# Second norm: squares and inverse root kept in PSUM banks instead of SBUF

## The diff under test

For the second norm (`idx` = 1) the squares go to the two halves (banks) of the PSUM tensor `psU`, a ring of two slots, where an SBUF ring of four was used; so a square waits for the add of two squares before, not of four. The root is written over the sums in `psS`, as in the first norm, the reciprocal works there in place, and the scaling reads it from there. The SBUF tiles `sq` and `rstd` are gone. The sum `acc`, `xT` and `xs` stay in SBUF, and no instruction is added or removed.

```diff
-        rstd = sb("rstd", 180, [T])
-        sq = sb("sq", 184, [4, 512])
...
                 if count % 16 >= 4 or idx:
-                    act.wait_ge(s_acc, count - 3)
+                    act.wait_ge(s_acc, count - (1 if idx else 3))
                 if idx:
-                    fn(sq[:, count % 4], xT[:, d, half(t)], ACT.Square).then_inc(s_sq, 1)
+                    fn(psU[:, half(count % 2)], xT[:, d, half(t)], ACT.Square).then_inc(s_sq, 1)
...
             def root(idx, t):
                 act.wait_ge(s_ms, 2 * idx + t + 1)
-                out_ = (rstd if idx else psS)[:, half(t)]
+                out_ = psS[:, half(t)]
                 fn(out_, psS[:, half(t)], ACT.Sqrt, scale=1.0 / D, bias=eps_col).then_inc(s_rt, 1)
...
             def add_square(idx, t, d):
                 count = 16 * idx + 8 * t + d
-                sum_, part = (acc, sq) if idx else (acc0, sq0)
+                sum_, part = (acc, psU[:, half(count % 2)]) if idx else (acc0, sq0[:, count % 4])
                 dve.wait_ge(s_sq, count + 1)
                 if d == 0:
-                    v.tensor_copy(sum_[:, half(t)], part[:, count % 4]).then_inc(s_acc, 1)
+                    v.tensor_copy(sum_[:, half(t)], part).then_inc(s_acc, 1)
                 else:
                     dve.wait_ge(s_acc, count)
-                    v.tensor_tensor(sum_[:, half(t)], sum_[:, half(t)], part[:, count % 4], ALU.add).then_inc(s_acc, 1)
+                    v.tensor_tensor(sum_[:, half(t)], sum_[:, half(t)], part, ALU.add).then_inc(s_acc, 1)
...
                 for u in parts:
-                    cols = (rstd if idx else psS)[:, 512 * t + 256 * u:512 * t + 256 * u + 256]
+                    cols = psS[:, 512 * t + 256 * u:512 * t + 256 * u + 256]
                     v.reciprocal(cols, cols).then_inc(s_rstd, 1)
...
-                v.scalar_tensor_tensor(xs[:, d % 4], xT[:, d, half(t)], scale[:, d:d + 1], rstd[:, half(t)],
+                v.scalar_tensor_tensor(xs[:, d % 4], xT[:, d, half(t)], scale[:, d:d + 1], psS[:, half(t)],
                                        ALU.mult, ALU.mult).then_inc(s_xr, 1)
```

## What the kernel has to compute

```python
def rmsnorm(x, w):
    y = x * lax.rsqrt(jnp.mean(x * x, axis=-1, keepdims=True) + NORM_EPS)
    return y * w

x = x + 0.5 * g1 * swiglu(modulate(rmsnorm(x, norm1_w), sh1, sc1), w_gu, w_down)
h = modulate(rmsnorm(x, norm2_w), sh2, sc2)        # h * (1 + scale) + shift
y = hybrid_mixer(h, ...)                           # begins with h @ w_in
x = x + g2 * y
...                                                # third norm, second feed-forward, final norm
```

## The kernel as it stood

| | |
|---|---|
| time, median of 3 runs | 1655.47 us |
| lowest and highest run | 1651.57 and 1771.11 us |
| the profiled execution: its time, its span on the slowest core | 1648.82 us, 1647.0 us |
| spans of the 8 cores in it | 1637.2 to 1647.0 us |
| mean granted TensorE clock, by core | 0.962 to 0.967 of full |
| TensorE matmul busy | 1488.3 us (90%) |
| VectorE busy | 895.9 us (54%) |
| GpSimd busy | 782.7 us (48%) |
| ScalarE busy | 615.7 us (37%) |
| TensorE's share of the chain that ended last | 75% |

### Its profile

One profiled execution on the slowest core, in us unless ns is written; L12 is line 12 of the kernel. 1 busy time (PEld: TensorE's weight loads), 2 busy tenths in 40 slices (PEclk: granted clock), 3 DMA queues, 4 the chain that ended last, 5 costly groups with the idle time before them and its releaser, 6 DMA issues.

```text
span 1647.0 us, 17427 instructions; the slowest of 8 cores (1637.2 to 1647.0 us)
## 1 busy us (share of the span) xinstructions
PE 1488.3 (90%) x6780; PEld 1202.1 (73%) x6780; DVE 895.9 (54%) x999; ACT 615.7 (37%) x762; POOL 782.7 (48%) x373
## 2 busy tenths in 40 slices
PE   3639999999999799999899999999889989988897
PEld 1328888888887688887678888778777877766675
DVE  5863556665222564237843334455555555767775
ACT  4433333333333321124442233334333424455664
POOL 1776777776675433334442323133223322156696
PEclk9769999999999899999999999999999999989899
DMA  9205666665324733213211110322212211277693
GB/s 295 73 25 158 184 185 189 175 203 178 97 77 133 233 107 103 74 58 87 89 64 51 65 39 26 115 77 78 89 64 77 81 60 64 91 254 270 229 341 129
DMA packets 53537, 205.52 MB, mean 125 GB/s; under 512 B 5968, under 2 KB 7120, under 8 KB 45392
## 3 DMA queue, kind: packets, MB, share of 16 engines
q1 hardware_dynamic: 53456, 204.41, 39.0%
HBM read 191.81 MB, written 12.58 MB: 124 GB/s over the span
## 4 chain that ended last, share of the span: by engine, by line
PE 75%; DVE 10%; ACT 4%; issue 3%; DMA 2%; POOL 1%; ACTq 0%; SPq 0%; DVEq 0%
PE psG L768 11%; PE psG L770 11%; PE psG L769 11%; PE psG L849 8%; PE psG L850 8%; PE psG L851 8%; PE psS L754 3%; DVE act_t L1912 2%; PE psG L1133 2%; DMA hid_raw<-hid_keep 1%; PE psU L1028 1%; PE psU L956 1%; PE psG L1135 1%; PE psG L1134 1%; PE psU L994 1%
## 5 line engine op out<-in xcount | busy, mean ns | idle before, releaser
L2163 POOL TENSOR_TENSOR w_lo<-w_raw,w_hi 128x1024 fp32r<-128x1024 f32 (+1 forms) x68 | 155.8, 2291 | 469.2 <-ACT w_hi L1173 469.2
L849 PE MATMUL psG<-set_hi,w_l 128*128 128x512 f32 x616 | 245.3, 398 | 42.9 <-DVE g0a L1750 29.4
L768 PE MATMUL psG<-h_hi,w_lo 128*128 128x512 f32 x592 | 251.0, 424 | 3.6 <-POOL w_lo L2163 1.7
L2186 POOL TENSOR_TENSOR w_l<-w_x,w_h 128x1024 fp32r<-128x1024 f32 (+1 forms) x88 | 191.9, 2181 | 122.2 <-ACT w_h L1208 122.2
L850 PE MATMUL psG<-set_lo,w_h 128*128 128x512 f32 x616 | 241.5, 392 | 0.0
L851 PE MATMUL psG<-set_hi,w_h 128*128 128x512 f32 x616 | 241.2, 392 | 0.0
L770 PE MATMUL psG<-h_hi,w_hi 128*128 128x512 f32 x592 | 235.5, 398 | 0.0
L769 PE MATMUL psG<-h_lo,w_hi 128*128 128x512 f32 x592 | 235.5, 398 | 0.0
L2243 POOL TENSOR_TENSOR piece_lo<-piece_raw,piece_hi 128x768 fp32r<-128x768 f32 (+1 forms) x53 | 151.4, 2881 | 81.9 <-ACT piece_hi L1448 81.8
L849 PEld LDWEIGHTS psG<-set_hi,w_l 128*128 128x128 f32 x616 | 116.8, 190 | 69.6 <-issue 43.7
L1173 ACT ACTIVATE w_hi<-w_raw 128x1024 fp32r<-128x1024 f32 (+1 forms) x69 | 69.6, 1009 | 249.2 <-PE psG L770 236.8
(11 more groups left out here) (300 smaller groups left out, 2554.3 us busy)
## 6 DMA issues: line engine op xcount, KB each, us to landing
piece_raw<-in_w_pieces SPq DMA_DIRECT2D x51, 1024.0 KB, 7.2
ada<-in_w_ada SPq DMA_DIRECT2D x56, 512.0 KB, 6.6
w_x<-in_w_gu SPq DMA_DIRECT2D x44, 512.0 KB, 7.8
w_raw<-in_w_win SPq DMA_DIRECT2D x37, 512.0 KB, 3.6
side_raw<-in_w_side SPq DMA_DIRECT2D x24, 512.0 KB, 4.2
hid_raw<-hid_keep SPq DMA_DIRECT2D x22, 512.0 KB, 7.0
ada_start<-in_w_ada SPq DMA_DIRECT2D x8, 1024.0 KB, 24.4
w_raw<-in_w_dn SPq DMA_DIRECT2D x16, 512.0 KB, 5.2
```

The costliest lines, as they stand in the source:

```text
L768: mm(out_, w_lo[:, j, k, :], hk[:, half(t)], start=(k == 0), stop=False)
L849: mm(out_, wl[:, k], s_hi[j][:, k], start=first, stop=False, skip_group_check=not opens)
L2163: g.tensor_tensor(w_lo[:, n % 2, 0:kt], w_raw[:, n % 2, 0:kt], w_hi[:, n % 2, 0:kt].bitcast(F32), ALU.subtract).then_inc(w_lo_done, 1)
L2186: g.tensor_tensor(lo, src, hi.bitcast(F32), ALU.subtract).then_inc(s_glo, 1)
```

## Timing with the edit

About level: a run takes 0.36% less time than it did.

| | before | after |
|---|---|---|
| time, median of 16 runs | 1656.62 us | 1649.78 us |
| lowest | 1651.4 us | 1645.68 us |
| ratio, 95% interval | | 0.9964 (0.995 to 0.9979) |
| profiled execution: its time, its span | 1648.82, 1647.0 us | 1646.19, 1644.4 us |
| spans of cores 0 to 3 | 1639.6 to 1644.4 us | 1633.6 to 1637.2 us |

The kernel is 0.36% faster (0.21 to 0.50%), 6.0 us of 1656.62. That answers within 2%, and it is clear of noise. Executions in which a die ran at a lower clock and the time was some per cent longer are in the medians of 16, but are left out of every ratio and mean; three of the experiments have too few others for a ratio, and one of the three (the six short gaps) has none, so that only its trace is read.

The account below looks back on a forecast made before the run. TensorE was taken to bound the kernel nearly everywhere, VectorE setting the pace after 780 us. Regaining 5.4 us of idle time and 1.35 us of slow clock, 6.8 together, takes about 1652 us to 1645 us, range 1637 to 1654.

Parts of the forecast that it names:

- an assumed level of 1652: Whole kernel before the change: fast executions of about 1652 us, from which 7 us off gives 1645 us.
- the mechanism on VectorE: Second norm: with a PSUM operand, two scalings take about 1.5 us, 2.2 less; the last add about 0.7, 2.1 less.
- The path: Second norm, after 780 us: VectorE, busy 17.91 of 20 us, sets the pace while scaling between the half products.
- the sum of the faster operations (11 us): Scalings in four half products and the last add: 11 us saved on VectorE, but the gain is only TensorE's 6.8 us.
- the earlier adds: Adds of squares before the last, second norm: hidden behind TensorE's product, so making them faster gives nothing.
- The ring of two: Squares' PSUM slots, second norm: cost nothing; otherwise each half product costs 2 us more, time 1685 us; slower had chance 0.02.
- the lost time: TensorE in the 20 us after 780 us: busy only 14.58, so 5.4 us of idle time come back.
- The slow clock of 0.73: TensorE, the 5 us after its idle time: granted clock 0.73, costing 1.35 us that come back.
- The second half's scalings: Second norm, second half of the tokens: they may hand their loads forward by another 1 us.
- The rest of the kernel: After the second norm: what follows is mostly TensorE's, so the gain should last to the end.

Follow-up runs that it names:

- the six short gaps: Changed kernel in which TensorE, before half products 10 to 15, waits for VectorE's update of the half product just before; no ratio, stage 89.7 to 91.3 us.

## Afterwards

### Why the prediction was right, and where it was not

The time fell by 0.36% (0.21 to 0.50%), 6.0 us, to 1649.78 us; 1645 us had been forecast, 7 us under an assumed level of 1652, with a range of 1637 to 1654. The kernel before came out at 1656.62 us in 16 runs, which makes most of the distance. The direction and the mechanism on VectorE were right, and so nearly was the size; but the size was right by luck, because two errors cancel.

**The main cause.** Before the change VectorE's adds of squares and its scalings had two large operands in SBUF, and stood still while GpSimd subtracted low weights out of SBUF. TensorE lost time to that in two ways. Three of its products began only when GpSimd's low weights were there (3.5 to 3.6 us of recorded waits on every core), and the sum over the partitions waited 1.8 to 1.9 us for the last add. The low weights were late because of the scalings. On core 6 before the change, two scalings end at 787.11 us, ScalarE goes on from them, GpSimd gets its high part and makes `h_lo`, then the low weights that stand behind it in its order, and then TensorE begins:

```profile
787.14 0.72 ACT L1197 ACTIVATE xs<-xs,mod 128x512 f32<-128x512 f32 x1 [1.50 <-DVE xs L1649]
...
788.61 1.30 POOL L2168 TENSOR_TENSOR h_lo<-xs,h_hi 128x512 fp32r<-128x512 f32 x1 [2.05 <-ACT h_hi L1198]
789.88 2.80 POOL L2163 TENSOR_TENSOR w_lo<-w_raw,w_hi 128x1024 fp32r<-128x1024 f32 x1
...
792.73 0.50 PE L768 MATMUL psG<-h_hi,w_lo 128*128 128x512 f32 x1 [1.74 <-POOL w_lo L2163]
```

With one operand in PSUM, two scalings take 1.40 us instead of 3.73, and the last add 0.69 instead of 2.76, with GpSimd running beside them. On cores at full clock the stage from the first square to the mixer's first product went from 91.1 to 83.1 us. That GpSimd is the cause, and not SBUF by itself, was shown by leaving all in SBUF and cutting GpSimd's subtractions there to 16 columns: two scalings took 1.41 us and the add 0.69. That VectorE's scalings are what TensorE paid for was shown by moving the root alone, with GpSimd's work as it was: the stage took 84.0 us instead of 91.1. The Trainium skill has the rule on its page "SBUF — State Buffer", section "Who interferes with whom": a VectorE instruction with two SBUF inputs contends with a GpSimd instruction that reads SBUF, as the second input comes through a shared read interface. The trace agrees: an add that began beside such a subtraction took 1.92 us and ended 0.54 us after the subtraction's end.

**The path.** The prediction read from VectorE's busy share (17.91 of 20 us) that it sets the pace. That is so at the origin, but TensorE did not wait for VectorE's update of a half product: of the four waits that the change removed, three ended with GpSimd's low weights, and only the one before the sum over the partitions with VectorE's last add.

**Which part pays.** The prediction held that the gain is not the sum of the faster operations (11 us) but what TensorE had lost, and that the earlier adds give nothing. Both are borne out. With the squares alone in PSUM the time from the first to the last square stayed 68.2 us, though the adds that had taken 1.92 us in it took 0.69; the stage lost 2.1 us, all of it behind the last square. With the root alone in PSUM the stage lost 7.1 us. The two together lost 8.0, not 9.2: with only the root moved, the last add took 1.45 us and TensorE waited 0.6 us for it, so that moving the squares too could give only 0.9 us more.

**The ring of two.** It was said to cost nothing, since VectorE adds a square before the update that the next square but one reads. With the squares alone moved, nothing got longer.

**The step that failed: the lost time and the clock.** The prediction counted 5.4 us of TensorE's idle time and 1.35 us of a clock of 0.73 behind it, and said that both come back and stay. Neither number was right.

- The lost time was more than 5.4 us; the stage got 8.0 us shorter at full clock. Busy time hides short gaps: in the windows before the change a matmul's record is 0.39 us long while the next starts 0.227 us after it, so each gap looks shorter than it is. The counts in the same rows would have told: 88 matmuls in 20 us without gaps, 59 in the 20 us with them, 29 fewer at 20 / 88 = 0.227 us, 6.6 us.
- The slow clock of 0.73 was worth little. It was a clock of 0.50, the level of 1.2 GHz, for about 4 us behind the wait for the last add. Four of the eight cores had 1.00 all through that stretch before the change, and their stage, 91.0 to 91.1 us, was at most 0.8 us shorter than that of the others.
- In its place a lower clock came that had not been there. With no gap left between its products, TensorE was granted 0.81 for 11 to 23 us on four of the eight cores, whose stage took 84.6 to 86.3 us instead of 83.1. In a second profile of the changed kernel it was six cores. Over many executions on that chip, the two cores without the drop ended 8.1 us earlier than before the change, and the other six 4.1 to 5.3 us. The time is that of the slowest core, so most of the 3 to 4 us are lost to it.

What brings this clock on is open. It goes with the missing gaps: in four profiles without gaps (the changed kernel twice, the root alone moved, and the kernel before with GpSimd's subtractions cut) 22 of 32 cores fell to 0.81 in this stage, for 10 to 23 us. In two with the gaps (the kernel before, and the squares alone moved) 2 of 16 did, for 5 us. Three of the four profiles without gaps and the one with the squares alone are from the same chip. With four waits of 1.5 us put back into TensorE in the changed kernel, on another chip, none of eight did, and the stage took 90.3 us. But the times speak against missing gaps as what starts it. In the kernel before, the first gap comes 53.1 us after the first square, and 19 of the 22 falls began earlier; with the four waits put back the first came after 45 us. With six gaps of about 0.9 us, on a third chip, six of eight cores fell, all of them before the first gap. So gaps may cut such a stretch short, and no run shows more than that. The Trainium skill describes a peak-current limiter that takes a die to 13/16 of its clock when several of its cores run dense matmuls (page "TensorE: Matmul & The Clock Gate", section "Seeing it yourself"). The level agrees with the 0.81 here; but here pairs of cores fell at different times, and cores 0 and 1 stayed at 1.00 while 2 and 3 of their die were at 0.81. Near the end of the kernel, from 1540 us on, all four cores of one die were at 0.81 together for 50 us and more.

**A small one.** The second half's scalings were to hand on 1 us more. With the last add already fast, the part behind the last square went from 20.8 to 20.4 us, so they gave 0.4 us at most. In the changed kernel with waits put back into TensorE that part was 20.7 to 20.8 us, although the scalings were fast, so even the 0.4 us are not shown to be theirs.

**The rest of the kernel.** The gain lasts to the end where the clock lets it: 8.0 us in the stage, 8.1 us over the whole span on the cores without the drop (by the spread of the executions, 6.4 to 9.9 us).

### What to carry to other kernels

Where VectorE is late only beside GpSimd, look at whether both read SBUF and whether VectorE's instruction has two large operands there; one operand moved to a free PSUM bank ends the stall without one instruction less. It pays only where one of TensorE's waits can be followed back to that instruction; here most of the way led through ScalarE and GpSimd's order of work, which no busy share tells. Size a gap between matmuls by counting them in the windows with and without it, not by busy time. When TensorE becomes dense on all eight cores, look at the granted clock of every core in that stretch before the gain is booked: here a lower clock took back 1.5 to 3.2 of 8.0 us on four cores. And before a clock is put down to something, compare when it fell with when that something happened.

### What the runs showed of the hardware that was not expected

- A granted clock of a flat 0.81, held for 5 to 23 us on pairs of cores in the middle of dense work, after some 60 us at 1.00 with matmuls as dense, and for 50 us and more on the four cores of a die near the end of the kernel. What else is different about these stretches was not tested.
- A PSUM operand is not faster in itself. The plain copy of a square took 1.66 us from SBUF beside GpSimd, 0.69 us from PSUM, and 0.43 us from SBUF with GpSimd idle; the add takes 0.69 us either way. The Trainium skill has the reason for the copy on its page "VectorE: DVE Perf Modes", section "Why PSUM operands drop a tier": the mode that doubles a float32 copy needs both SBUF read ports. The 0.43 against 0.69 us agree in direction.
- The scalings slow GpSimd too: the same subtraction took 2.26 us beside the scalings from SBUF, and 1.85 us once they read PSUM. Beside an earlier add from SBUF, which began after it, it took 1.85 us as well.
